# Small rows loaded before the first weights, router transposes taken from the residual, and ranks in five products

### Which function is being tuned?

```python
def rms_norm(x, g):
    y = xf * lax.rsqrt(jnp.mean(xf * xf, -1, keepdims=True) + RMS_EPS)
    return (y * g.astype(jnp.float32)).astype(x.dtype)

def hier_moe(x, wg1, bg1, wg2, bg2, w_gate, w_up, w_down):
    group_prob = jax.nn.softmax((x @ wg1).astype(f32) + bg1, axis=-1)
    group = jnp.argmax(group_prob, axis=-1)
    fine = jnp.einsum('td,gde->tge', x, wg2).astype(f32) + bg2
    fine = jnp.take_along_axis(fine, group[:, None, None], axis=1)[:, 0]
    top_p, top_e = lax.top_k(jax.nn.softmax(fine, axis=-1), TOP_K)
    ...   # each token's rank within its expert, then silu(x Wg) * (x Wu) @ Wd, weighted and added

def trunk(x):
    for i in range(DEPTH):
        h = rms_norm(x, norm_mix[i])
        mix = ...            # layer 0: RG-LRU and RWKV-7 mixer; layer 1: window attention
        x = x + mix.astype(x.dtype)
        h = rms_norm(x, norm_ffn[i])
        x = x + hier_moe(h.reshape(B * S, D), ...).reshape(B, S, D)
```

### What does the change do?

The parameter rows are issued ahead of the first weight slot instead of behind it. For the two router norms (`j` odd), TensorE transposes the raw residual `X` with a strided view, so `hT` lacks the factor `rstd`, and the logits are multiplied by `rstd` on VectorE; `xm` is still built, and the last tile's norm is done after its `hT` copies. The ranks and the totals come from five products over a widened `Eany0` with a zero fifth block, in place of fourteen of 32 columns, and TensorE waits for `xm` after them.

```diff
         def pe_turn_norm(pe, j, t):
-            pe.wait_ge(xn_ready, TT * j + t + 1)
+            if j % 2:
+                pe.wait_ge(x_updated, 8 * (j - 1) + 2 * t + 2)
+            else:
+                pe.wait_ge(xn_ready, TT * j + t + 1)
...
             for c in range(KC):
-                mm = nc.tensor.transpose(turn_bank(j, t, c // 4)[:, (c % 4) * P:(c % 4 + 1) * P], XN[j][:, t, c * P:(c + 1) * P], ident[:, :])
+                src = X[:, t, :].rearrange("p (q c) -> p c q", c=KC)[:, c, :] if j % 2 else XN[j][:, t, c * P:(c + 1) * P]
+                mm = nc.tensor.transpose(turn_bank(j, t, c // 4)[:, (c % 4) * P:(c % 4 + 1) * P], src, ident[:, :])
...
         def dve_out_norm(dve, step, j, done):
...
-                dve_norm(dve, step, j, t)
+                if t < TT - 1:
+                    dve_norm(dve, step, j, t)
             dve_hT(dve, j, TT - 1)
+            dve_norm(dve, step, j, TT - 1)
 
         def act_out_norm(act, j):
             for t in range(TT):
                 if t and j % 2:
                     act_hT(act, j, t - 1)
+                if t == TT - 1 and j % 2:
+                    act_hT(act, j, t)
                 act.wait_ge(x_updated, 8 * (j - 1) + 2 * t + 2)
                 act_norm_tile(act, j, t)
                 if t and not j % 2:
                     act_hT(act, j, t - 1)
-            act_hT(act, j, TT - 1)
+            if not j % 2:
+                act_hT(act, j, TT - 1)
...
-        Eany, at = carve(AR, at, [TT, EXPERTS])
+        Eany0, at = carve(AR, at, [TT + 1, EXPERTS])
+        Eany = Eany0[:, 0:TT, :]
...
         def dve_moe(dve, step, l):
             m = moe[l]
+            step(nc.vector.memset(Eany0[:, TT, :], 0.0))
             dve.wait_ge(lg_done, l + 1)
             b = HEADS + 36 * l
             step(nc.vector.tensor_tensor(lg, bank[2][:, 0:144].rearrange("p (t e) -> p t e", t=TT),
-                                         bb[:, b:b + 36].unsqueeze(1).to_broadcast([P, TT, 36]), ALU.add))
+                                         rstd[:, 0:TT].unsqueeze(2).to_broadcast([P, TT, 36]), ALU.mult))
+            step(nc.vector.tensor_tensor(lg, lg, bb[:, b:b + 36].unsqueeze(1).to_broadcast([P, TT, 36]), ALU.add))
...
         def pe_moe(pe, l):
             m = moe[l]
             pe.wait_ge(choice_ready, l + 1)
+            nc.tensor.matmul(bank[3][:, 0:(TT + 1) * EXPERTS], chunkmask[:, 0, 0, :], Eany0.rearrange("p t e -> p (t e)"),
+                             start=True, stop=False)
             for t in range(TT):
-                o = bank[3][:, t * EXPERTS:(t + 1) * EXPERTS]
-                mm = nc.tensor.matmul(o, chunkmask[:, 0, 0, :], Eany[:, t, :], start=True, stop=(t == 0))
-                for b in range(t):
-                    mm = nc.tensor.matmul(o, ones[:, :], Eany[:, b, :], start=False, stop=(b == t - 1))
-            for t in range(TT):
-                mm = nc.tensor.matmul(bank[3][:, TT * EXPERTS:(TT + 1) * EXPERTS], ones[:, :], Eany[:, t, :],
-                                      start=(t == 0), stop=(t == TT - 1))
+                mm = nc.tensor.matmul(bank[3][:, (t + 1) * EXPERTS:(TT + 1) * EXPERTS], ones[:, :],
+                                      Eany[:, t, :].unsqueeze(1).to_broadcast([P, TT - t, EXPERTS]),
+                                      start=False, stop=(t == TT - 1))
             mm.then_inc(rank_done, 1)
+
+            pe.wait_ge(xn_ready, TT * (2 * l + 2))
...
             for n in range(6):
-                if n == 1:
+                if n == 0:
                     for name, r in ROWS[7:]:
                         v = row(name)
                         sp.dma_start(vrows[r:r + v.shape[0], 0, :], v).then_inc(vec_loaded, 16)
                     for name, r in (("rw_mu_l", B_MUL), ("rw_mu_r", B_MUR)):
                         v = row(name)
                         sp.dma_start(vrows[r:r + v.shape[0], 1, :], v).then_inc(vec_loaded, 16)
+                if n == 1:
                     sp.wait_ge(vec_loaded, 16 * 19)
```

### Where does the old version spend its time?

One profiled execution on the slowest core, in us unless ns is written; L12 is line 12 of the kernel. 1 busy time (PEld: TensorE's weight loads), 2 busy tenths in 40 slices (PEclk: granted clock), 3 DMA queues, 4 the chain that ended last, 5 costly groups with the idle time before them and its releaser, 6 DMA issues.

```text
span 1959.0 us, 22615 instructions
## 1 busy us (share of the span) xinstructions
PE 1804.3 (92%) x8984; PEld 892.1 (46%) x8984; DVE 676.3 (35%) x1285; ACT 449.8 (23%) x926; POOL 73.6 (4%) x110
## 2 busy tenths in 40 slices
PE   6999789989997999999999989878979999999997
PEld 3434478878644333333333344666543333333332
DVE  3169776776332311111111245673241111111114
ACT  3284422222421111111111132342111111111111
POOL 4120000000000000000000200000000000000002
PEclk9999888998997999999999989887979999999999
DMA  8000000001242799999999972100039999999997
GB/s 290 5 0 1 1 1 1 1 1 44 87 172 86 291 429 430 428 429 429 428 429 429 368 271 86 43 1 1 0 159 368 431 428 428 430 429 429 430 428 274
DMA packets 68230, 460.95 MB, mean 235 GB/s; under 512 B 18700, under 2 KB 19846, under 8 KB 43590
## 3 DMA queue, kind: packets, MB, share of 16 engines
q1 hardware_dynamic: 56118, 435.90, 53.6%
q10 hardware_dynamic: 9744, 15.77, 2.1%
q0 software_dynamic: 2304, 8.39, 1.3%
HBM read 442.21 MB, written 17.83 MB: 235 GB/s over the span
## 4 chain that ended last, share of the span: by engine, by line
PE 81%; DVE 10%; ACT 5%; issue 2%; DMA 2%; SPq 0%; POOL 0%; DVEq 0%; ACTq 0%; POOLq 0%
PE bank L706 21%; PE bank L732 12%; PE bank L680 11%; PE bank L1969 6%; PE bank L929 4%; PE bank L1008 3%; PE bank L2265 3%; PE bank L2105 2%; PE bank L688 2%; ACT hT L458 2%; PE bank L2114 2%; PE bank L2096 1%; PE bank L994 1%; DVE X L1799 1%; PE bank L273 1%
## 5 line engine op out<-in xcount | busy, mean ns | idle before, releaser
L706 PE MATMUL bank<-ring,arena 128*64 128x512 f32 x2048 | 450.4, 592 | 1.6 <-DVE arena L538 1.6
L605 DVE TENSOR_TENSOR arena<-arena,bank 64x512 f32<-64x512 f32 x64 | 68.3, 1067 | 626.0 <-ACT arena L466 626.0
L706 PEld LDWEIGHTS bank<-ring,arena 128*64 128x64 f32 x2048 | 146.8, 137 | 293.4 <-issue 291.3
L680 PE MATMUL bank<-arena 128*64 128x512 f32 x1024 | 235.8, 602 | 7.3 <-DVE arena L605 4.9
L732 PE MATMUL bank<-ring,arena 128*64 128x512 f32 x1024 | 237.4, 606 | 0.9 <-ACT arena L470 0.9
L1969 PE MATMUL bank<-hT,ring 128*128 128x512 f32 x336 | 147.3, 598 | 6.1 <-ACT arena L1418 4.0
L680 PEld LDWEIGHTS bank<-arena 128*64 128x64 f32 x1024 | 74.2, 139 | 156.3 <-issue 129.8
L466 ACT ACTIVATE arena<-bank 64x512 f32<-64x512 f32 x64 | 37.9, 592 | 401.1 <-PE bank L706 401.1
L732 PEld LDWEIGHTS bank<-ring,arena 128*64 128x64 f32 x1024 | 68.6, 138 | 124.3 <-issue 123.1
L538 DVE TENSOR_TENSOR arena<-bank,gffn 128x512 f32<-128x512 f32 x64 | 44.3, 692 | 188.8 <-PE bank L688 188.8
L1969 PEld LDWEIGHTS bank<-hT,ring 128*128 128x128 f32 x336 | 64.1, 192 | 88.0 <-issue 86.5
(11 more groups left out here) (364 smaller groups left out, 1957.9 us busy)
## 6 DMA issues: line engine op xcount, KB each, us to landing
ring<-in_moe_w_gate_dram SPq DMA_DIRECT2D x64, 2048.0 KB, 10.9
ring<-in_moe_w_up_dram SPq DMA_DIRECT2D x64, 2048.0 KB, 15.8
ring<-in_moe_w_down_dram SPq DMA_DIRECT2D x64, 2048.0 KB, 13.1
expert_rows<-arena ACTq DMA_DIRECT2D x120, 128.0 KB, 8.3
ring<-in_rec_w_in_dram SPq DMA_DIRECT2D x5, 2048.0 KB, 12.9
ring<-in_att_w_in_dram SPq DMA_DIRECT2D x3, 2048.0 KB, 8.5
ring<-in_rec_w_out_dram SPq DMA_DIRECT2D x2, 2048.0 KB, 7.9
ring<-in_att_w_out_dram SPq DMA_DIRECT2D x2, 2048.0 KB, 19.8
```

The costliest lines, as they stand in the source:

```text
L605: nc.vector.tensor_tensor(hb[0:CAP, par, :].rearrange("s (f p) -> s p f", f=4), sg[0:CAP, par, :].rearrange("s (p f) -> s p f", f=4), bank ...
L680: mm = nc.tensor.matmul(bank[2][h * CAP:(h + 1) * CAP, :], onehot[:, par, t, :], xm[:, t, h * 512:(h + 1) * 512], start=(t == 0), stop=(t ...
L706: mm = nc.tensor.matmul(bank[par][k * CAP:(k + 1) * CAP, :], xg[:, par, c, :], W[k][:, c * FF:(c + 1) * FF], start=(c == 0), stop=(c == KC ...
```

### How fast was the old version?

| what | before |
|---|---|
| time, median of three runs | 1960.43 us (1951.36 to 1962.71) |
| profiled execution: its own time, its span | 1960.83 us, 1959.0 us |
| mean granted TensorE clock | 0.949 |
| TensorE busy | 1804.3 us, 92% of the span |
| VectorE, ScalarE, GpSimd busy | 676.3, 449.8, 73.6 us |
| chain that ended last | TensorE 81%, VectorE 10%, ScalarE 5%, issue 2%, DMA 2% |
| DMA | 460.95 MB, mean 235 GB/s |

### Did it help?

New time over old: 0.9891, so faster.

The kernel after takes 1936.88 us (median of six runs, 1933.44 to 1943.01), against 1960.1 us for six runs of the kernel before: ratio 0.9891, 95% interval 0.9867 to 0.9915. It is about 1.1% faster, 23.2 us between the medians; the interval holds 1% too.

The account below looks back on a forecast made before the run. It took a chain of short waits around a busy TensorE as the bound, expert loops untouched. 3.8 + 2 x (2.0 - 0.3 + 3.8) = 14.8 us gave 1945.6; it predicted 1945 us, range 1934 to 1956.

Parts of the forecast that it names:

- Start: Start of the kernel: first projection begins near 21.1 instead of 24.87, held by GpSimd's constants; gain 3.8 us, not 7.
- the tiles would otherwise be turned by 17.5: Start of the kernel: with rows landed near 9, last tile normed and turned by about 17.5, without the wait for constants.
- Turn of the last tile: Router, twice: reading X directly gains 2.0 us, not 2.9, because the previous tile's router products hold TensorE until 608.16.
- One more VectorE operation: Router logits, twice: one added VectorE operation of the size of the 0.32 one, costing about 0.3 us.
- Ranks: Rank products, twice: 28 passes taking 6.0 us become ten taking 2.2; gain 3.8 us.
- Upside: Last router products: a shorter pause before them may keep the clock high, up to 1.7 us each, not counted.
- The root and the norm of the last tile: Router, twice: the last tile's root and xm run under the last router products; no separate size given.
- the strided read of X: Turns: eight-element stride might double the 0.109 us weight load of 64 turns; with the late root, 10 us come back.
- The other half of that case: Router logits: the multiply waits for the late root; together with doubled weight loads, 10 us come back.

### Why was the prediction right, and where it was off?

The main cause of the gain is shown: three short stretches around a waiting TensorE became shorter. The start went from 24.9 to 21.5 us, and the stretch between the output projection and the first expert from 22.9 to 16.8 and from 22.8 to 16.9, together 15.4 us. Both traces of the changed kernel repeat it (15.9 in the second), and each part alone gives its share in its own stage: 3.4 with only the rows moved, 3.5 per layer with only the ranks rewritten, 2.6 per layer with only the norm moved, which adds up to about 15.6. These shares are read from the stages of the traces: in whole times the three parts alone took 1952.6, 1949.1 and 1951.2 us, and the unchanged kernel beside them took 1952.1 in ten runs and 1956.2 in 31 others, so those times cannot show a part. The forecast was 14.8 us for a time of 1945; the median came out at 1936.9, inside the range, 23.2 us under the kernel before. Timed once more the two took 1936.9 and 1956.7, 19.9 us apart.

Term by term:

- **Start, forecast 3.8 us because GpSimd's constants would hold the first projection.** Measured 3.3. The mechanism is shown: with TensorE's wait for the constants moved some 55 us later the projection started at 20.3 instead of 21.5, 0.10 us behind the last copy of a transposed tile, so the first weights were there too, though issued 3.1 us later than before. The term came out 0.5 us short because the constants themselves came 0.36 us later than before (21.18 against 20.82). The forecast that the tiles would otherwise be turned by 17.5, for a gain of 7 us, was wrong. The last tile's turn ended at 18.67 and its copies at 19.85, because VectorE takes the transposed tiles and the norms in one order, so the last tile's root, ready at 13.3, is inverted only at 16.30; and one of its multiplies took 1.23 us against 0.76 while GpSimd's mask operation beside it took 0.98 against 0.65. The Trainium skill, "SBUF — State Buffer", section "Who interferes with whom", says that some VectorE operations and GpSimd's exclude each other at a shared pair of ports; these two rows fit that, but three other multiplies beside GpSimd's operations took only 0.75 to 0.88 us, and no run here isolated it.
- **Turn of the last tile 2.0 us earlier, since the router products of the tile before still hold TensorE.** Right: from the end of the projection to the turn 3.65 us became 1.71. The first thing freed was hidden behind the second, so the 2.9 us of square, root and multiply were not to be had in full.
- **One more VectorE operation, 0.3 us.** Right, 0.32.
- **Ranks, 6.0 to 2.2 us.** They went from 6.17 to 2.43, a gain of 3.74 for a forecast of 3.8.
- **Upside of up to 1.7 us per layer, not counted, from a clock that stays high over the last router products.** It came in part: 3.61 us at a granted clock of 0.50 became 2.75 at 0.67 in layer 0 and 3.00 at 0.61 in layer 1. Leaving it out of the sum was the term that was too small, by 0.9 and 0.6 us.
- **The root and the norm of the last tile run under those products.** Only just: in layer 0 VectorE was free 0.1 us before the products ended (608.66 and 608.75). In layer 1 of the changed kernel's second trace the products took 2.31 us and the norm ended last, 0.3 us behind them. So the norm caps the upside, and 1.7 us could not be had in full.
- **Against it, the strided read of X might double the weight loads.** It did not: the eight transposes of a tile still take 0.88 us among the projection's products (0.87 before) and 0.97 after the router products, and with this part alone both stages shrank. The other half of that case, the logits waiting for the late norm, did happen with this part alone, where in layer 0 the router products ran fast (2.03 us) and VectorE's `xm` ended 0.6 us behind them; the stage still came out 2.7 us shorter.

What the sum did not hold is the rest, 4 to 8 us by the comparison taken. It lies in stages that the change does not touch, and it goes with the granted clock. In the second comparison the changed kernel's mean clock was 0.9547 and the old one's 0.9494. Taking away 12 us at about 0.50 (the router stage went from 22.9 us at 0.61 to 16.8 at 0.65) and 3.4 us at 1.00 would by itself give 0.9521. Among runs of the kernel before alone, 0.956 went with 1947.17 us and 0.943 with 1967.05, which is 1.5 us for each 0.001, so the other 0.0026 is worth about 4 us, as an estimate. Whether the change raises it is open. For chance: the kernel before, sent once more unchanged, had a mean clock of 0.9519 against 0.9497 and 1953.8 us against 1957.0 in the mean, 3.2 us from nothing; and its attention loop took 97.6 us where the first trace had 101.4. Also for chance: the changed kernel with only the wait for the constants moved took 1938.9 us, 17.8 under the kernel before, of which its touched stages give 17.0; its mean clock was 0.9525. Against chance alone: both comparisons of the full change gave the same ratio, 0.9891 and 0.9889. No run settles it.

So the hold at the start, the turns and the ranks had the right mechanisms, and the sum was nearly right: the 15.4 us of the touched stages would give 1944.7. That is in part two errors that offset each other, the start 0.5 us too high and the last router products 1.5 us too low in both layers together. The time of the turns at the start was wrong, and the norm had less cover than assumed. That the median lies another 8 us lower is in no term. The chance that it gave to faster by over 1%, 0.22, was low: it took the untouched stages as equal on both sides. The measured 1.1% is itself not clear of 1%, as both intervals hold it.

### What carries over to other kernels?

When a wait on a chain is to be taken away, look for the second wait that ends just behind it on the same engine: here the router products left 2.0 of 2.9 us, and the constants 3.3 of the 4.6 us that the start gave without them. Tiny products are priced by their number more than by their columns: 28 passes with 896 columns in all took 6.17 us, and ten with 960 took 2.43, at the same granted clock. So look for fewer and wider ones that share an operand. And where two traces differ in stages that nobody touched, trace the unchanged kernel again before crediting anything beyond the touched stages.

### What did the runs show of the hardware?

- In the attention loop the granted clock of TensorE varies from execution to execution between 0.73 and 0.82 of the full 2.4 GHz, and the loop's length with it between 101.7 and 94.9 us, while VectorE's and ScalarE's busy times stay within 0.9 us. TensorE pauses there often (81.3 us busy of 101.5); in the expert stages, where it hardly pauses, the clock is 0.98 to 0.99 in all eight traces, and the last stage varies by 3 us in 514.
- Passes of up to 128 columns cost nearly the same whatever their columns. At a granted clock of 1.00 eight transposes of 128 columns took 0.87 us, 0.109 us each, and sixteen router passes of 36 columns 1.71 us, 0.107 each. The old rank products, behind a pause of 5.9 us and at a granted clock of 0.50, took 0.215 us for each pass of 32 columns; the new ones of 128 to 32 columns took 1.56 us for eight, 0.195 each, at 0.50 too. The Trainium skill, "TensorE: Matmul & The Clock Gate", section "LDWEIGHTS (loading the stationary operand)", gives a load time that goes by the columns of the stationary operand (the one held in the array) alone, 107 ns for 128 by its formula, as an estimate. The passes at the full clock agree; those at 0.50 took twice that.
- Transposes whose source is read with a step of eight float32 elements took no more time in the stream: 0.88 us for eight against 0.87 with packed elements. The records of their weight loads are longer, at least 186 ns against 138, but hidden there.
